# Moving four pairs of split-weight buffers to other addresses modulo 256 bytes

## The chip, the core and the metric

The kernel runs on one core of one Trainium2 chip. The metric is the device time of one execution in microseconds (us). Five engines run their own instruction queues and meet at semaphores: TensorE (matrix products, written PE in the rows; its weight loads are PEld), VectorE (DVE), ScalarE (ACT), GpSimd (POOL) and SyncE (SP), which here only issues DMA transfers. SBUF is the on-chip memory: 128 partitions, each with its own bytes; an address below is the byte offset inside a partition, the same in all partitions. PSUM is the memory into which TensorE writes.

## What is computed

Two transformer blocks, one after the other, each of two layers, on 256 tokens of width 1024, all in float32. Nearly all arithmetic is products of the tokens with weight matrices. Cut to what matters here:

```python
# first block, per layer (DEPTH = 2)
z = rms_norm(x, norm_mix[l]) @ w_in[l]                 # then attention, gated recurrence, convolution
x = x + mix @ w_out[l]
x = x + square(relu(rms_norm(x, norm_mlp[l]) @ w_mlp_in[l])) @ w_mlp_out[l]
# second block, per layer
h = x @ w_in                                           # then linear or dilated attention, memory attention
x = layer_norm(DN_ALPHA * x + concat([mix, mo]) @ w_out[l])
f = peer(x)    # scores of 128 + 128 keys, top 16, 16384 experts: gelu(x . u[e]) * gate, times v[e]
x = layer_norm(DN_ALPHA * x + f)
```

The expert layer is computed densely: all 16384 rows of `u` and `v` are multiplied, and a table of gates, zero for experts that were not chosen, sets what counts.

## The kernel before

**The weights** come as one stream of panels, each 128 partitions x 2048 float32 (1 MB). Panel i uses slot i modulo 4 of four slots. SyncE loads it into `RAW[:, slot]` (L363 and L364). ScalarE rounds it to the float32r type in `HI[slot]` (L447), VectorE subtracts and leaves the rest in `LO[slot]` (L957; in two halves at L1474, and on GpSimd at L1559 for 22 panels). A product of two float32 operands, each split in this way, is then three float32r matmuls: high by high, and the two mixed ones. All of them are made in the helper `three` (L1589, L1590, L1591), with the first operand stationary (a weight load of 128 columns before each matmul) and the second moving. TensorE loads the next matmul's stationary operand while the present one streams its moving operand, so at every moment two reads of SBUF run side by side.

**Which operand moves** differs by stage.

- Most panels ("c" mode in `half`, and `expert_in`) have the weights stationary and the tokens moving: `XH` and `XL`, the tokens' high and low part, 256 columns at a time. In the rows this is `lin<-xh,hi`, `lin<-xl,hi`, `lin<-xh,lo` (the moving operand stands first). 48 such matmuls make a panel. The same form with the memory's tokens is `lin<-memh,hi`.
- The second feed-forward product (`HH`, `HL` stationary, weights moving, 512 columns: `lin<-hi,hh`), the output projection (`lin<-hi,xh`, 512 columns) and `expert_out` (`AH`, `AL` stationary, weights moving, 512 columns: `m<-hi,ah`) have it the other way round. 24 such matmuls make a panel of `expert_out`.

**The expert layer** of each of the two layers of the second block runs 32 panels of `expert_in`, then 32 times one panel of `expert_out` and one of `expert_in`, then 32 panels of `expert_out`. By the count of panels ahead of them, in the alternating part `expert_out` uses slots 1 and 3 and `expert_in` slots 0 and 2, in both layers.

**Where the buffers lie.** The helper `at` hands out SBUF addresses in rising order, each a multiple of 64 bytes. Modulo 256, and with all row and slice steps that TensorE takes being multiples of 512 bytes, this is what the build places:

| tile | before | after |
|---|---|---|
| `HI[0..3]` and `LO[0..3]` | 128 each | 48, 80, 56, 72 |
| `XH`, `XL` | 192 | 0 |
| `HH`, `HL`, `AH`, `AL`, `MEMH`, `MEML` | 128 | 64 |

Before, then, every pair of split-weight buffers lay 64 bytes ahead of the tokens (modulo 256) and exactly level with the feed-forward, expert and memory values.

Of the kernel before, what the change touches and what calls it, by code (L numbers as in the profile page):

```python
# [8 lines left out]
F32R = mybir.dt.float32r  # L9
# [4 lines left out]
AX = mybir.AxisListType  # L14

P = 128
TOK = 256
TT = TOK // P
D = 1024
KT = D // P  # L20
DEPTH = 2
HP = 2048
SLOTS = 4
# [26 lines left out]
UNIT = 4  # L50
UNITS = TOK // UNIT
TABLE_AT = 12
# [3 lines left out]
STORE = 32  # L56
STORES = TOK // STORE
UPS = STORE // UNIT
# [72 lines left out]
def build(nc, stream, x_in, mem_in, const_in, par_in, lb_in, par2_in, wg2_in, mask_in, lev_in, rows_in, sk_in, out):  # L131
    ctx = ExitStack()
    with ctx:
# [8 lines left out]
        cursor = [(nc.sbuf_base + 63) // 64 * 64]  # L142
        end = nc.sbuf_usable_end // 64 * 64

        def at(name, shape, dt=F32, off=None):
            size = int(np.prod(shape[1:])) * (2 if dt == BF16 else 4)
            o = cursor[0] if off is None else off
            if off is None:
                cursor[0] += (size + 63) // 64 * 64
            assert o + size <= end, (name, o + size, end)  # L150
            return nc.alloc_sbuf_tensor_at(name, list(shape), dt, offset=o)

        RAW = at("raw", [P, SLOTS, HP])
        HI = [at(f"hi{i}", [P, HP], F32R) for i in range(SLOTS)]
        LO = [at(f"lo{i}", [P, HP], F32R) for i in range(SLOTS)]
        cursor[0] += 64
        XH = at("xh", [P, KT, TOK], F32R)
        XL = at("xl", [P, KT, TOK], F32R)
        cst0 = cursor[0]
        CST = at("cst", [P, N_CONST])  # L160
        SMALL = at("small", [P, 112])
        X = at("x", [P, TT, D])
        mix0 = cursor[0]
        LBS = at("lbs", [P, 16], off=end - 64)
        PR = at("pr", [P, DEPTH, N_PAR], off=end - 64 - 704)
# [3 lines left out]

        E = at("e", [P, 2, 2 * TOK])  # L170
        F = at("f", [P, 2, 2 * TOK])
# [182 lines left out]
        def _(sp):  # L354
            sp.dma_start(X[:], x_in.rearrange("(t p) d -> p t d", p=P)).then_inc(sem("x_loaded"), 16)
            for i in range(SLOTS):
# [11 lines left out]
            sp.wait_ge(sem("x_final"), 1)  # L368
            sp.dma_start(out.rearrange("(t p) d -> p t d", p=P), X[:]).then_inc(sem("out_stored"), 16)
            sp.wait_ge(sem("out_stored"), 16)  # L370
# [67 lines left out]
        def _(act):  # L438
# [3 lines left out]
            def hi(i, it=0):  # L442

                act.wait_ge(raw_loaded[i % SLOTS], 16 * (i // SLOTS + 1) + it * 16)
                if i >= SLOTS:
                    act.wait_ge(hp_used, i + 1 - SLOTS + it * SLOTS)
                act.activation(HI[i % SLOTS][:], RAW[:, i % SLOTS, :], ACT.Copy).then_inc(hi_ready, 1)  # L447

# [25 lines left out]
            def rms_rows(junk):  # L474
                for tt in range(TT):
                    a.step(act.activation(junk[:, tt, :], X[:, tt, :], ACT.Square, accum_out=SMALL[:, tt:tt + 1]))
                rstd(SMALL[:, 2:4], SMALL[:, 0:2], D, EPS, sem("row_rstd"))
# [139 lines left out]
            for l in range(DEPTH):  # L617
# [176 lines left out]
                act.wait_ge(sem("x_ready"), 2 * l + 2)  # L794
                act.dma_start(x_scr, X[:]).then_inc(sem("x_spilled"), 16)
                act.dma_start(SK[:], sk_in[l]).then_inc(sem("keys_loaded"), 16)
# [81 lines left out]
                for s in range(PAIRS):  # L878
# [8 lines left out]
                    if s == PAIRS - 16:  # L887
                        act.wait_ge(sem("al_ready"), s00 + s)
                        act.dma_start(X[:], x_scr).then_inc(sem("x_back"), 16)
                        act.dma_start(ROWS[:], rows_in[2 * l + 1].partition_broadcast(P)).then_inc(sem("x_back"), 16)  # L890
# [5 lines left out]
        def eight_heads_dve(dve, v, l, between):  # L896
            scale = HEAD ** -0.5

            def head_max(n):
                c = 16 + 8 * (n % 4)  # L900
                dve.wait_ge(sem("sc_done"), 8 * l + n + 1)
                v.step(dve.tensor_reduce(SMALL[:, c:c + 2], SB[n % 3][:].rearrange("p (q k) -> p q k", q=2), AX.X, ALU.max))
                v.step(dve.tensor_scalar(SMALL[:, c + 2:c + 4], SMALL[:, c:c + 2], -scale, None, ALU.mult), sem("nb_ready"))
# [46 lines left out]
        def _(dve):  # L950
# [3 lines left out]
            def lo(i, it=0):  # L954

                dve.wait_ge(hi_ready, i + 1 + it * 4)
                dve.tensor_tensor(LO[i % SLOTS][:], RAW[:, i % SLOTS, :], HI[i % SLOTS][:].bitcast(F32), ALU.subtract).then_inc(lo_ready, 1)  # L957

# [251 lines left out]
            for l in range(DEPTH):  # L1210
# [258 lines left out]
                def lo_part(i, c):  # L1469

                    part = slice(HP // 2 * c, HP // 2 * c + HP // 2)
                    if c == 0:
                        dve.wait_ge(hi_ready, i + 1)
                    ins = dve.tensor_tensor(LO[i % SLOTS][:, part], RAW[:, i % SLOTS, part], HI[i % SLOTS][:, part].bitcast(F32), ALU.subtract)  # L1474
                    if c == 1:
# [42 lines left out]
        def _(pool):  # L1518
# [34 lines left out]
            for l in range(DEPTH):  # L1553
# [3 lines left out]
                for i in range(w0 + 3, d0 + POOL_LO):  # L1557
                    pool.wait_ge(hi_ready, i + 1)
                    pool.tensor_tensor(LO[i % SLOTS][:], RAW[:, i % SLOTS, :], HI[i % SLOTS][:].bitcast(F32), ALU.subtract).then_inc(lo_ready, 1)  # L1559
                for i in range(2):  # L1560
# [9 lines left out]
        def _(pe):  # L1570
# [27 lines left out]
            def half(i, modes, it=0, hh=XH, hl=XL, k0=0, first=True, last=True, between=lambda c: None, inst=None):  # L1598
# [8 lines left out]
                s, b = i % SLOTS, PS[i % 4]  # L1607
                wh, wl = (t[s][:].rearrange("p (k n) -> p k n", k=KT) for t in (HI, LO))
                if modes == "rr":
# [24 lines left out]
            def wide(i, i0, n, hh, hl, k0, first, last, low={}):  # L1634

                pe.wait_ge(lo_ready, i + 1)
                wh, wl = (t[i % SLOTS][:].rearrange("p (k n) -> p k n", k=KT // 2) for t in (HI, LO))
                for tt in range(TT):
# [231 lines left out]
            for l in range(DEPTH):  # L1870
# [137 lines left out]
                else:  # L2008
# [41 lines left out]
                    def out_half(u, tt):  # L2050
# [5 lines left out]
                        if reads_before(j) > 0:  # L2056
                            pe.wait_ge(bank_free[j % 4], reads_before(j))
                        wh, wl = (t[(o + u) % SLOTS][:].rearrange("p (k n) -> p k n", k=KT // 2) for t in (HI, LO))
                        for k in range(KT // 2):
# [281 lines left out]
```

## Time and profile before

| | |
|---|---|
| median of 2 runs | 2750.89 us (2749.39 to 2752.4) |
| the profiled execution: its own time, its span | 2755.33 us, 2753.2 us |
| TensorE busy | 2676.4 us, 97% of the span |
| TensorE weight loads busy (beside the matmuls) | 2435.3 us, 88% |
| VectorE, ScalarE, GpSimd busy | 1707.2 us (62%), 1374.2 us (50%), 191.4 us (7%) |
| mean granted clock of TensorE | 0.993 |
| moved by DMA | 515.99 MB, 187 GB/s over the span |

Busy times of matmuls overlap: a matmul of 256 columns is shown as about 280 ns long, while the next one starts 113 to 120 ns after it. The pace of TensorE is therefore read from starts: the time from the first start to the last in a stretch, divided by the number of steps between them. The text calls that the gap. A granted clock of 1.00 is TensorE's level of 2.4 GHz, 0.50 that of 1.2 GHz.

### The profile page before, as it was taken

Reading aid. Unit: us, or ns where it says so; the run is one execution under the profiler, and the core shown is the slowest. Engines: PE = TensorE matmul, PEld = TensorE weight load, DVE = VectorE, ACT = ScalarE, POOL = GpSimd, SP = SyncE. Lnnn points to the kernel's source line nnn. Section 1 sums busy time; section 2 is a strip of 40 time slices with the busy share of each in tenths; the row PEclk is TensorE's granted clock in tenths of the full one; section 3 lists DMA queues with packets and bytes.
Section 4 is the critical chain, followed back from the end, with each engine's and each line's share of the span. In section 5 each row is a group of like instructions: output and inputs, shape, how many; then the busy total and the mean of one; then the engine's idle time right before and its main releaser. Section 6 shows DMA issues by size and latency. Waiting matters only on the chain.

```text
span 2753.2 us, 45677 instructions
## 1 busy us (share of the span) xinstructions
PE 2676.4 (97%) x18520; PEld 2435.3 (88%) x18520; DVE 1707.2 (62%) x2680; ACT 1374.2 (50%) x1713; POOL 191.4 (7%) x130
## 2 busy tenths in 40 slices
PE   8989999899999999999999999999999999999997
PEld 7869889699898999999999888988999999999886
DVE  5646556465455899745555565566899645555665
ACT  5555443654354568644444444444568544444442
POOL 0210000400001600000000000002500000000000
PEclk9999999999999999999999999999999999999999
DMA  5315552155535436756565675524356755565672
GB/s 217 108 66 213 188 213 93 62 187 189 186 135 192 152 135 248 287 196 222 200 225 199 234 270 198 188 77 144 135 183 245 274 200 214 206 221 211 231 263 87
DMA packets 74411, 515.99 MB, mean 187 GB/s; under 512 B 8272, under 2 KB 8544, under 8 KB 18592
## 3 DMA queue, kind: packets, MB, share of 16 engines
q1 hardware_dynamic: 58576, 424.70, 43.3%
q0 software_dynamic: 10208, 43.45, 4.5%
q10 hardware_dynamic: 5488, 45.91, 4.0%
q8 instruction: 96, 1.57, 0.2%
q14 instruction: 43, 0.35, 0.0%
HBM read 474.19 MB, written 39.85 MB: 187 GB/s over the span
## 4 chain that ended last, share of the span: by engine, by line
PE 87%; DVE 9%; ACT 2%; issue 1%; DMA 1%; POOL 1%; ACTq 0%; DVEq 0%; POOLq 0%
PE lin L1589 17%; PE lin L1591 17%; PE lin L1590 17%; PE m L1589 9%; PE m L1591 8%; PE m L1590 8%; PE m L2126 4%; DVE lo L957 1%; PE m L1708 1%; POOL w L1531 1%; PE m L1729 1%; PE m L2025 0%; PE m L2105 0%; PE m L1741 0%; DVE x L1188 0%
## 5 line engine op out<-in xcount | busy, mean ns | idle before, releaser
L957 DVE TENSOR_TENSOR lo<-raw,hi 128x2048 fp32r<-128x2048 f32 x357 | 818.0, 2297 | 657.7 <-ACT hi L447 656.6
L447 ACT ACTIVATE hi<-raw 128x2048 fp32r<-128x2048 f32 x403 | 769.3, 1912 | 482.7 <-PE m L1591 342.8
L1589 PE MATMUL lin<-xh,hi 128*128 128x256 f32 x3376 | 964.6, 286 | 14.7 <-DVE lo L957 7.3
L1590 PE MATMUL lin<-xl,hi 128*128 128x256 f32 x3376 | 944.0, 280 | 0.0
L1591 PE MATMUL lin<-xh,lo 128*128 128x256 f32 x3376 | 944.0, 280 | 0.0
L1589 PEld LDWEIGHTS lin<-xh,hi 128*128 128x128 f32 x3376 | 636.5, 189 | 23.7 <-DVE lo L957 8.8
L1590 PEld LDWEIGHTS lin<-xl,hi 128*128 128x128 f32 x3376 | 635.7, 188 | 3.6 <-issue 1.0
L1591 PEld LDWEIGHTS lin<-xh,lo 128*128 128x128 f32 x3376 | 635.9, 188 | 0.0
L1589 PE MATMUL m<-hi,ah 128*128 128x512 f32 x1024 | 400.4, 391 | 0.0
L1591 PE MATMUL m<-hi,al 128*128 128x512 f32 x1024 | 399.0, 390 | 0.0
L1590 PE MATMUL m<-lo,ah 128*128 128x512 f32 x1024 | 398.2, 389 | 0.0
L819 ACT ACTIVATE h<-lin 128x512 f32<-128x512 f32 x128 | 76.3, 596 | 344.5 <-PE lin L1591 322.4
L1591 PEld LDWEIGHTS m<-hi,al 128*128 128x128 f32 x1024 | 192.2, 188 | 41.9
L1589 PEld LDWEIGHTS m<-hi,ah 128*128 128x128 f32 x1024 | 192.2, 188 | 37.9 <-DVE al L1467 0.7
L1590 PEld LDWEIGHTS m<-lo,ah 128*128 128x128 f32 x1024 | 192.3, 188 | 37.8
L2126 PE MATMUL m<-ob,oa 128*128 128x128 f32 x1024 | 135.4, 275 | 0.1
L2126 PEld LDWEIGHTS m<-ob,oa 128*128 128x128 f32 x1024 | 124.8, 191 | 1.0 <-issue 0.3
L1565 POOL DMA_DIRECT2D g<-gate_table x32 | 28.4, 887 | 1381.9 <-DVE h L1462 996.4
L1559 POOL TENSOR_TENSOR lo<-raw,hi 128x2048 fp32r<-128x2048 f32 x22 | 101.5, 4614 | 329.0 <-DVE lo L957 282.7
L1589 PE MATMUL lin<-hi,xh 128*128 128x256 f32 (+2 forms) x336 | 111.5, 332 | 3.1 <-DVE xl L972 2.0
L1451 DVE TENSOR_SCALAR ob<-cst,pb,pf 128x128 f32<-128x128 f32 x384 | 109.5, 342 | 0.0
L1590 PE MATMUL lin<-lo,xh 128*128 128x256 f32 (+2 forms) x336 | 109.2, 325 | 0.0
(358 smaller groups left out, 2935.2 us busy)
## 6 DMA issues: line engine op xcount, KB each, us to landing
raw<-stream SPq DMA_DIRECT2D x403, 1024.0 KB, 4.8
gate_table<-stg ACTq DMA_DIRECT2D x16, 2048.0 KB, 10.7
g<-gate_table POOLq DMA_DIRECT2D x32, 1024.0 KB, 8.2
rows<-rows ACTq DMA_DIRECT2D x4, 1024.0 KB, 6.9
memh<-mem_turned_scratch POOLq DMA_DIRECT2D x3, 1024.0 KB, 5.3
meml<-mem_turned_scratch POOLq DMA_DIRECT2D x3, 1024.0 KB, 8.9
x_scratch<-x ACTq DMA_DIRECT2D x2, 1024.0 KB, 4.2
x<-x_scratch ACTq DMA_DIRECT2D x2, 1024.0 KB, 6.8
```

The costliest lines, as they stand in the source:

```text
L447: act.activation(HI[i % SLOTS][:], RAW[:, i % SLOTS, :], ACT.Copy).then_inc(hi_ready, 1)
L819: act.activation(H[:, s % AHEAD, :], PS[s % 4][:], ACT.Gelu).then_inc(sem("ge_ready"), 1)
L957: dve.tensor_tensor(LO[i % SLOTS][:], RAW[:, i % SLOTS, :], HI[i % SLOTS][:].bitcast(F32), ALU.subtract).then_inc(lo_ready, 1)
L1451: ins = dve.tensor_scalar(ob[:, j, :], cst("iota"), PB[:, 1, t + j:t + j + 1], PF[:, t + j:t + j + 1], ALU.is_equal, ALU.mult)
L1531: ins = pool.tensor_tensor(sums, sums, tap_product(i), ALU.add)
L1559: pool.tensor_tensor(LO[i % SLOTS][:], RAW[:, i % SLOTS, :], HI[i % SLOTS][:].bitcast(F32), ALU.subtract).then_inc(lo_ready, 1)
L1565: pool.dma_start(G[c % 2][:].rearrange("p g b t -> p g (b t)"), tab[l][:, :, GB * STORE * c:GB * STORE * c + GB * STORE].rearrange("g a x ...
L1589: pe.matmul(out_, ah, bh, start=first, stop=False, **kw)
L1590: pe.matmul(out_, ah, bl, start=False, stop=False, **kw)
L1591: return pe.matmul(out_, al, bh, start=False, stop=last, **kw)
L1708: last[j] = pe.matmul(to[:, 64 * tt:64 * tt + 64].rearrange("p (b m) -> p b m", m=m), KS[o, d, t], halves(QS[o, d, t], m)[:, :, 1 - d, :], ...
L2126: ins = pe.matmul(M[k % 4][:, KEYS * t:KEYS * t + KEYS], oa[:, t, :], ob[:, t, :], start=True, stop=True)
```

## The change

No instruction is added, removed, moved or resized: both programs have the same 16209 instructions in the same order on each engine. Only addresses in SBUF differ. The split-weight buffers are allocated inside a region that begins at a multiple of 256 bytes; each gets an offset of its own (`HI_OFF`, `LO_OFF`), and since the allocator takes multiples of 32 bytes only, the tile is made 8 elements longer and a slice cuts the remaining bytes off its front. `HI_PLACE` orders the slots in the region by rising offset, so that none overlaps. The tokens then begin at 0 modulo 256, and everything from `mix0` on (the feed-forward, expert and memory values among it) at 64.

```diff
+LINE = 256
+HI_OFF = [48, 80, 56, 72]
+HI_PLACE = [0, 3, 1, 2]
+LO_OFF = [48, 80, 56, 72]
+LO_PLACE = [0, 3, 1, 2]
...
-        HI = [at(f"hi{i}", [P, HP], F32R) for i in range(SLOTS)]
-        LO = [at(f"lo{i}", [P, HP], F32R) for i in range(SLOTS)]
-        cursor[0] += 64
+        base = (cursor[0] + LINE - 1) // LINE * LINE
+        HI = [at(f"hi{i}", [P, HP + 8], F32R, off=base + 4 * HP * HI_PLACE[i] + HI_OFF[i] // 32 * 32)[:, HI_OFF[i] % 32 // 4:HI_OFF[i] % 32 // 4 + HP] for i in range(SLOTS)]
+        base += 4 * HP * SLOTS + LINE
+        LO = [at(f"lo{i}", [P, HP + 8], F32R, off=base + 4 * HP * LO_PLACE[i] + LO_OFF[i] // 32 * 32)[:, LO_OFF[i] % 32 // 4:LO_OFF[i] % 32 // 4 + HP] for i in range(SLOTS)]
+        cursor[0] = base + 4 * HP * SLOTS + LINE
         XH = at("xh", [P, KT, TOK], F32R)
         XL = at("xl", [P, KT, TOK], F32R)
...
         X = at("x", [P, TT, D])
+        cursor[0] = (cursor[0] + LINE - 1) // LINE * LINE + 64
         mix0 = cursor[0]
```

After it, slots 0 to 3 lie 48, 80, 56 and 72 bytes behind the tokens, and -16, +16, -8 and +8 bytes behind the feed-forward, expert and memory values.

## Rows read from the trace of the kernel before

**Rows 1.** The page: busy time, share of the span, instructions of each engine.

```profile
PE 2676.4 (97%) x18520; PEld 2435.3 (88%) x18520; DVE 1707.2 (62%) x2680; ACT 1374.2 (50%) x1713; POOL 191.4 (7%) x130
```

**Rows 2.** The page: the chain that ended last, by engine.

```profile
PE 87%; DVE 9%; ACT 2%; issue 1%; DMA 1%; POOL 1%; ACTq 0%; DVEq 0%; POOLq 0%
```

**Rows 3.** The costliest groups by shape: count | busy us, mean ns | idle before.

```profile
L1589 PE MATMUL lin<-xh,hi 128*128 128x256 f32 x3376 | 964.6, 286 | 14.7 <-DVE lo L957 7.3 <-DMA sk<-keys 4.9 <-DVE xl L972 1.2
L1589 PE MATMUL m<-hi,ah 128*128 128x512 f32 x1024 | 400.4, 391 | 0.0
L1589 PE MATMUL lin<-hi,hh 128*128 128x512 f32 x256 | 99.6, 389 | 0.0
L1589 PE MATMUL lin<-hi,xh 128*128 128x256 f32 x176 | 51.0, 290 | 2.0 <-DVE xl L972 2.0
L1589 PE MATMUL lin<-hi,xh 128*128 128x512 f32 x128 | 51.8, 405 | 1.1 <-ACT mix L769 0.5 <-DVE xl L1309 0.4
```

**Rows 4.** Waits in 1190 to 1500 us: who for whom, us, times, longest.

```profile
DVE lo L957 <- ACT hi L447: 150.0, 55, 5.7
ACT hi L447 <- PE m L1591: 76.9, 28, 6.2
```

**Rows 5.** The alternating part by windows: busy of each engine, clock, DMA share.

```profile
1197.00:1497.00 300.00, 300.00 (x1941) 273.74 (x1941) 155.72 (x108) 130.56 (x108) 6.19 (x7) 1.00 0.60 213
```

**Rows 6.** Timeline, tokens moving, feed-forward: 96 steps from first to last.

```profile
219.82 0.28 PE L1590 MATMUL lin<-xl,hi 128*128 128x256 f32 x1
...
231.12 0.28 PE L1590 MATMUL lin<-xl,hi 128*128 128x256 f32 x1
```

**Rows 7.** Timeline, tokens moving, first input projection: 126 steps.

```profile
29.86 0.28 PE L1591 MATMUL lin<-xh,lo 128*128 128x256 f32 x1
...
44.15 0.28 PE L1591 MATMUL lin<-xh,lo 128*128 128x256 f32 x1
```

**Rows 8.** Timeline, memory's tokens moving: 27 steps.

```profile
195.38 0.28 PE L1591 MATMUL lin<-memh,lo 128*128 128x256 f32 x1
...
198.62 0.28 PE L1591 MATMUL lin<-memh,lo 128*128 128x256 f32 x1
```

**Rows 9.** Timeline, weights moving past feed-forward values: 51 steps.

```profile
299.93 0.39 PE L1590 MATMUL lin<-lo,hh 128*128 128x512 f32 x1
...
311.49 0.39 PE L1590 MATMUL lin<-lo,hh 128*128 128x512 f32 x1
```

**Rows 10.** Timeline, weights moving past tokens, 512 columns: 42 steps.

```profile
853.01 0.39 PE L1589 MATMUL lin<-hi,xh 128*128 128x512 f32 x1
...
862.81 0.39 PE L1589 MATMUL lin<-hi,xh 128*128 128x512 f32 x1
```

**Rows 11.** Timeline, one pair of expert panels: 48 steps, then 24.

```profile
1192.00 0.28 PE L1589 MATMUL lin<-xh,hi 128*128 128x256 f32 x1
...
1197.66 0.40 PE L1589 MATMUL m<-hi,ah 128*128 128x512 f32 x1
...
1203.13 0.28 PE L1589 MATMUL lin<-xh,hi 128*128 128x256 f32 x1
```

**Rows 12.** Timeline, float32 operations that don't use the split buffers.

```profile
18.60 1.91 PE L1584 MATMUL m<-cst,xs 128*128 128x128 f32 x16
...
123.66 3.62 PE L1815 MATMUL lin<-cst 128*128 128x256 f32 x16
```

**Rows 13.** Windows (TensorE alone) and timeline at the lower clock: 10 steps.

```profile
976.20:978.20 2.00, 2.00 (x11) 0.50 0.92 385
...
976.20 0.41 PE L1591 MATMUL lin<-xh,lo 128*128 128x256 f32 x1
...
978.34 0.41 PE L1589 MATMUL lin<-xh,hi 128*128 128x256 f32 x1
```

**Rows 14.** Operations reading UP from 4n bytes behind its start: ns min/median/max.

```profile
L1763 PE MATMUL lin<-up,dg x124: 377/379/484, 111.1 to 513.3; 128*128 128x256 f32 x124
L525 ACT ACTIVATE eg<-up,pr x32: 492/502/520, 111.6 to 513.0; 128x256 f32<-128x256 f32 x32
```

## The prediction

> **What bounds the kernel now.** I read the page first: TensorE is busy for 97% of the span [rows 1] and makes up 87% of the chain that ended last [rows 2]. The groups by shape come next, because they say which kinds of matmul fill that time [rows 3]. Each row there stands for one of three lines with the same count. So 3 x 3376 = 10128 matmuls of 256 columns have tokens moving past stationary weights, 3 x 1024 = 3072 of 512 columns have weights moving past expert values, 768 past feed-forward values and 384 past tokens, and 528 of 256 columns past tokens; 192 more have the memory's tokens. The waits say who has slack: in the alternating part of the expert layer VectorE waits for ScalarE and ScalarE waits for TensorE, 76.9 us in 300 [rows 4], while the window row has TensorE busy for all of the 300 us, VectorE for 156 and ScalarE for 131, with the DMA engines at 0.60 [rows 5]. Nothing but TensorE's own pace sets the end there.
>
> The pace is read from starts, and it is not one number. All of the following stretches are at the full granted clock. Tokens moving: 11.30 us over 96 steps, a gap of 117.7 ns [rows 6], but 14.29 us over 126 steps, 113.4 ns, in the input projection [rows 7]. The memory's tokens, level with the weights modulo 256: 3.24 us over 27 steps, 120.0 ns [rows 8]. Weights moving, 512 columns: 11.56 us over 51 steps, 226.7 ns, past feed-forward values, which are level with them [rows 9]; 9.80 us over 42 steps, 233.3 ns, past tokens, 64 bytes away [rows 10]. One pair of expert panels takes 5.66 us for 48 steps (117.9 ns) and 5.47 us for 24 (227.9 ns) [rows 11].
>
> What would it be without any disturbance? The nearest rows are float32 operations that don't touch the split buffers. 16 transposes, each with a weight load of 128 columns, take 1.91 us less the last one's shown 0.27, so 15 steps at 109.3 ns; 16 matmuls that stream for as long as 512 float32r columns take 3.62 less 0.38 us, so 15 steps at 216 ns [rows 12]. At half the clock ten float32r matmuls of 256 columns take 2.14 us, 214 ns each [rows 13], which at the full clock would be 107. So the gaps above hold 4 to 11 ns (256 columns) and 11 to 17 ns (512 columns) that belong to neither the streaming nor the load. They are absent at the lower clock (256 columns at 1.2 GHz are 213.3 ns). They are also stepped: 113.3, 120.0, 226.7 and 233.3 ns are 17, 18, 34 and 35 times 6.67 ns, and 117.8 is one of the first and two of the second. I read them as two reads of SBUF, the moving and the stationary one, that now and then want the same thing at the same time. That they depend on the relative address is made likely by rows 9 against rows 10, same shape, other distance. That something else matters too is shown by rows 6 against rows 7, same shape, same distance, 4.4 ns apart.
>
> A rule of the Trainium skill speaks against this. "SBUF — State Buffer", section "Who interferes with whom", says that TensorE and ScalarE never wait on anyone at SBUF, each having ports of its own, and TensorE two. By that rule the addresses cannot matter and the time would stay at 2751 us. The trace doesn't agree as far as the gaps of rows 6 to 10 go, though none of them proves that an address is the cause.
>
> **The change, part by part.** It adds and removes no instruction. All it can do is alter what existing ones take.
>
> *Start addresses off 64 bytes.* ScalarE writes and VectorE reads and writes tiles that now begin 16, 24, 8 or 16 bytes past a multiple of 32. The nearest rows are operations that read UP at 4n bytes behind its start, n from 0 to 30: the ScalarE one takes 492 to 520 ns, the matmul 377 ns at least and 379 in the median [rows 14]. I take 0. Were all of ScalarE's and VectorE's operations 6% slower, as 520 against 492 would allow, that would be 8 and 9 us in 300, and their idle time there (169 and 144 us in rows 5) hides it. With that cover gone and every panel handed from one to the other in series, it would be at most 17 us in 300, 6% of the time.
>
> The Trainium skill, "Advanced Engine Details and Errata", section "SBUF Cachelines", has lines of 16 bytes and asks for at least two hits in each. The new offsets are multiples of 8 bytes, so two float32 fall into the first and the last line; by this rule too the misalignment costs nothing, and an offset of 4 or 12 bytes would have cost something.
>
> *Distance to the tokens.* It goes from 64 ahead to 48, 80, 56, 72 behind. The trace has no such distance. Bounds from rows: below, 109.3 ns a matmul (rows 12), above, 120.0 (rows 8). Of the 10128, about 576 are at 113.4 now (the input projections of both layers and the shared projection are stretches like rows 7), the other 9552 at 117.8. The lower end gives 9552 x 8.5 + 576 x 4.1 = 84 us less, the upper end 9552 x 2.2 + 576 x 6.6 = 25 us more. I take the middle of the two paces that this shape shows beside the tokens, 115.6: four different distances should spread the panels over both. That is 9552 x 2.2 = 21 us less, and 1 us more for the 576.
>
> *Distance to expert and feed-forward values.* From level to 16 or 8 bytes either way. Bounds: 216 ns (rows 12) and 233.3 (rows 10), against 227.9 for 3072 and 226.7 for 768. The lower end gives 37 + 8 = 45 us less, the upper 17 + 5 = 22 us more. The new distance is nearest to the level rows 9 and 11, so I take no change.
>
> *The 384 matmuls of 512 columns past tokens* at 233.3 have at most 384 x 17.3 = 7 us to give; I take 1. The 528 + 192 others are worth at most 5 us; I take 0.
>
> Sum: 2755.3 (the profiled execution's own time) - 21 + 1 - 0 - 1 = 2734. The median of the runs lies 4.4 us below that execution, which makes **2730 us**. All lower ends together give 84 + 45 + 7 + 5 = 141 us less, about 2610; all upper ends 47 us more, about 2798.
>
> **The rivals.**
>
> *B, the coincidence breaks.* Everything before lay at whole multiples of 64 bytes, so the two reads of SBUF kept the same step relative to each other. Distances of 8 and 16 bytes could take that away. If each matmul then fell back by one step to the lowest one seen or implied (113.3 for 256 columns, 33 x 6.67 = 220.0 for 512), the gain is 9552 x 4.5 + 3072 x 7.9 + 768 x 6.7 + 384 x 13.3 = 43 + 24 + 5 + 5 = 77 us: 2674. For it: rows 7 show that 113.3 is reachable with the very same instructions. Against: rows 9 and 11 have no lower pace anywhere, and in rows 7 the distance was 64 as well.
>
> *C, a step more.* The shape with tokens moving gets one more step of 6.67 ns than now: 10128 x 6.67 = 68 us, 2819. For it: the order of the two tiles is turned round (weights now behind, as only the shape of rows 10 had it from the moving side), and rows 10 are the worst pace in the trace. Against: no stretch of 256 columns exceeds 120. It decides the sign at 2% when the mean gap of these 10128 passes 117.6 + 55/10.128 = 123 ns.
>
> *D, the distance is not what matters.* Rows 6 and 7 differ at the same distance, so it may be the moment at which a stretch begins that sets its pace. Then nothing changes: 2751. The same holds if the skill's rule is right for a reason that I don't see.
>
> **How the numbers follow.** A, the mixture, 0.42; B 0.26; C 0.18; D 0.14. The forecast is A's. A's own range is 2705 to 2798, from all panels with tokens moving at 113.3 and nothing else to all upper ends. B reaches from 2705 down to the lower ends, with about 0.08 below 2650; C from 2790 up, with about 0.10 above 2805. Range: 2650 to 2805. What can be told from no change is about 2%, 55 us, so 2696 and 2806 are the borders: faster takes B and a little of A, 0.28; slower takes most of C, 0.18 with the rest of the upper tail; within 2% 0.54.
>
> **What would show it.** In the changed profile, the same stretches give the gap. A is right if stretches with tokens moving split into slots at about 113 and about 118 to 120, and `m<-hi,ah` stays within 2 ns of 228. B is right if the alternating part's pair takes less than 48 x 113.4 + 24 x 220 = 10.7 us instead of 11.13, C if it takes more than 11.4, D if every stretch of rows 6 to 11 repeats to 0.5 ns. The busy time of VectorE and of ScalarE in the alternating part should keep 156 and 131 us in 300 within 1%, but for a change of pace; if it doesn't, the misalignment costs something after all. The prediction would be wrong if a distance of less than 64 bytes opened a regime that no row here has, in either direction, above all since the share of slots differs by stage: in the alternating part slots 0 and 2 meet the tokens and 1 and 3 the expert values.

## The result, and the profile after

The changed kernel takes 2777.93 us (median of 2 runs, 2775.03 and 2780.83) against 2750.89 us before: a ratio of 1.009, interval 1.007 to 1.011, so 19 to 30 us slower. Forecast were 2730 us: the wrong direction, inside the range. The profiled execution is the one of 2775.03 us, 19.7 us longer than that of before. First the page and the groups by shape of the changed kernel (its lines are 8 further down, so L1589 to L1591 are now L1597 to L1599).

```profile
PE 2699.2 (97%) x18520; PEld 2444.6 (88%) x18520; DVE 1706.0 (62%) x2680; ACT 1374.4 (50%) x1713; POOL 181.6 (7%) x130
...
PE 87%; DVE 8%; ACT 1%; issue 1%; POOL 1%; DMA 1%; ACTq 0%; POOLq 0%; DVEq 0%
```

```profile
L965 DVE TENSOR_TENSOR lo<-raw,hi 128x2048 fp32r<-128x2048 f32 x357 | 818.1, 2297 | 680.3 <-ACT hi L455 679.2
L455 ACT ACTIVATE hi<-raw 128x2048 fp32r<-128x2048 f32 x403 | 769.5, 1912 | 502.2 <-PE m L1599 357.9 <-PE lin L1599 125.6 <-issue 12.7
...
L1597 PE MATMUL lin<-xh,hi 128*128 128x256 f32 x3376 | 967.5, 287 | 13.8 <-DVE lo L965 6.6 <-DMA sk<-keys 4.9 <-DVE xl L980 1.2
L1597 PE MATMUL m<-hi,ah 128*128 128x512 f32 x1024 | 405.5, 396 | 0.0
```

Against [rows 1, 3]: TensorE is busy 22.8 us longer, and the 512-column groups carry most of it (400.4 to 405.5 us for one line of three, while the far larger group with tokens moving went from 964.6 to 967.5). The two groups that write nearly all of the moved buffers did not change; of before they read:

```profile
L957 DVE TENSOR_TENSOR lo<-raw,hi 128x2048 fp32r<-128x2048 f32 x357 | 818.0, 2297 | 657.7 <-ACT hi L447 656.6
L447 ACT ACTIVATE hi<-raw 128x2048 fp32r<-128x2048 f32 x403 | 769.3, 1912 | 482.7 <-PE m L1591 342.8 <-PE lin L1591 121.3 <-issue 12.5
```

(GpSimd writes `LO` for 22 panels; its operation went from 4614 to 4175 ns, so it at least did not lose. Its times in a profile are rough.)

In the alternating part TensorE still has no idle time (against [rows 5]; here the window of the changed kernel), and does 1926 matmuls in 300 us instead of 1941:

```profile
1197.00:1497.00 300.00, 300.00 (x1926) 271.87 (x1925) 154.79 (x107) 129.15 (x108) 6.19 (x7) 1.00 0.60 210
```

Now the pace. A panel of the four slots is a run of 24 or 48 matmuls, and slots are used in turn, so a gap can be read for each slot. In all that follows, the gap is taken from the end of a panel's first third to its last matmul, 15 steps for 512 columns and 31 for 256; starts are printed to 10 ns, so a row pair is good to 0.7 and 0.3 ns. The tables give the gap that most panels of a slot show; single panels differ, mostly the first or last of a stretch. Timeline of the changed kernel, past feed-forward values: slot 0 (16 bytes behind them), then slot 1 (16 ahead):

```profile
299.39 0.40 PE L1599 MATMUL lin<-hi,hl 128*128 128x512 f32 x1
...
302.94 0.40 PE L1599 MATMUL lin<-hi,hl 128*128 128x512 f32 x1
...
305.03 0.39 PE L1599 MATMUL lin<-hi,hl 128*128 128x512 f32 x1
...
308.50 0.39 PE L1599 MATMUL lin<-hi,hl 128*128 128x512 f32 x1
```

That is 3.55 / 15 = 237 and 3.47 / 15 = 231 ns, where [rows 9] have 226.7. Tokens moving, slot 1 (80 bytes), in the input projection, which answers [rows 7], and in the feed-forward part, which answers [rows 6]: 3.68 / 31 = 118.7 ns in both.

```profile
27.63 0.28 PE L1598 MATMUL lin<-xl,hi 128*128 128x256 f32 x1
...
31.31 0.28 PE L1599 MATMUL lin<-xh,lo 128*128 128x256 f32 x1
...
214.38 0.28 PE L1598 MATMUL lin<-xl,hi 128*128 128x256 f32 x1
...
218.06 0.28 PE L1599 MATMUL lin<-xh,lo 128*128 128x256 f32 x1
```

A pair of expert panels, against [rows 11]: 5.66 us for the 48 (117.9 ns, as before) and 5.58 us for the 24 (232.5 instead of 227.9), 11.24 us together instead of 11.13.

```profile
1195.31 0.28 PE L1597 MATMUL lin<-xh,hi 128*128 128x256 f32 x1
...
1200.97 0.41 PE L1597 MATMUL m<-hi,ah 128*128 128x512 f32 x1
...
1206.55 0.28 PE L1597 MATMUL lin<-xh,hi 128*128 128x256 f32 x1
```

All slots, gaps in ns:

| shape | before | slot 0 | slot 1 | slot 2 | slot 3 |
|---|---|---|---|---|---|
| weights ahead of x by | -64 | 48 | 80 | 56 | 72 |
| tokens moving, 256 | 117.8, in places 113.3 | 117.9, five panels 123.5 | 118.7 | 117.9, alternating 117.5 | 118.4 |
| weights past tokens, 512 | 233.3 | 233.3 | 231.1 | 232.4 | 235.5 |
| weights ahead of values by | 0 | -16 | 16 | -8 | 8 |
| past feed-forward values, 512 | 226.7 | 236.5, one panel 226.7 | 231.8 | 231.4 | 233.3 |
| past expert values, 512 | 226.7 | 236.5, two panels 233.3 | 231.8 | 231.4 | 232.5 alternating, 233.3 after |

("Ahead by d" means here: the start address modulo 256 is larger by d. It is the diff's sign, and the one used from here on.) Summed over the 403 panels, each from its first start to the next start on TensorE after its last, in us:

| panels | before | after | difference |
|---|---|---|---|
| 160 with 512 columns past feed-forward and expert values, 3840 matmuls | 875.3 | 896.5 | +21.2 |
| 47 of the input projections, mix stages and shared projection | 322.6 | 328.6 | +6.0 |
| 44 of expert-in ahead of the alternating part, from the eleventh of each layer | 358.9 | 360.5 | +1.6 |
| 32 of feed-forward up | 181.4 | 182.0 | +0.6 |
| 64 of expert-in in the alternating part | 362.0 | 361.6 | -0.4 |
| 20 of the output projections and the memory | 116.8 | 115.8 | -1.0 |
| 36: in each layer the 8 panels of the expert layer's query projection and the first 10 of expert-in, with their waits | 218.5 | 214.2 | -4.4 |
| all | 2435.6 | 2459.3 | +23.7 |

The other 4.0 us between +23.7 and the +19.7 of the span lie ahead of the first panel and between panels, in work of other shapes and in waits.

The row of -4.4 us is no gain in pace. 3.0 us of it are the first query panel of each layer (7.29 and 7.30 us before, 5.78 and 5.79 after). TensorE waits there before and after, and nearly as long; but before, its granted clock then fell to 0.50 (1.2 GHz), and after it stayed at 1.00 (2.4 GHz). Before, both layers:

```profile
883.53 0.51 PE L1589 MATMUL lin<-xh,hi 128*128 128x256 f32 x1 [2.29 <-DMA sk<-keys]
...
884.00:886.00 2.00, 2.00 (x12) 0.50 0.08 21
...
1903.50 0.39 PE L1589 MATMUL lin<-xh,hi 128*128 128x256 f32 x1 [2.62 <-DMA sk<-keys]
...
1904.00:1906.00 2.00, 2.00 (x13) 0.56 0.00 0
```

After, both layers:

```profile
888.02 0.39 PE L1597 MATMUL lin<-xh,hi 128*128 128x256 f32 x1 [2.26 <-DMA sk<-keys]
...
1916.69 0.39 PE L1597 MATMUL lin<-xh,hi 128*128 128x256 f32 x1 [2.61 <-DMA sk<-keys]
```

Another 0.9 us in each layer are the three panels around a wait for VectorE further on (2.59 us before in both layers, 1.67 and 1.69 after). In the first layer the clock fell after this wait too, in the window 976 to 978, which is [rows 13]. That fall cost nothing that can be seen: the three panels took 21.57 us before in the first layer and 21.58 in the second, where the clock stayed at 1.00. Before:

```profile
974.27 0.39 PE L1589 MATMUL lin<-xh,hi 128*128 128x256 f32 x1 [2.59 <-DVE lo L957]
...
976.00:978.00 2.00, 2.00 (x11) 0.50 0.88 365
```

After:

```profile
976.58 0.39 PE L1597 MATMUL lin<-xh,hi 128*128 128x256 f32 x1 [1.67 <-DVE lo L965]
...
976.00:978.00 2.00, 1.42 (x12) 1.00 0.22 25
```

So in these two executions falls of the clock hide a part of what the change costs.

### The profile page after: what moved, and what is told of

It reads as the page before. It is cut to its first block, busy times and chain, and to the rows that moved or that the text cites. A ratio compares the mean times of both kernels' runs of the same rounds, so it can differ in the third digit from the quotient of the medians.

```text
span 2772.9 us, 45677 instructions
## 1 busy us (share of the span) xinstructions
PE 2699.2 (97%) x18520; PEld 2444.6 (88%) x18520; DVE 1706.0 (62%) x2680; ACT 1374.4 (50%) x1713; POOL 181.6 (7%) x130
## 4 chain that ended last, share of the span: by engine, by line
PE 87%; DVE 8%; ACT 1%; issue 1%; POOL 1%; DMA 1%; ACTq 0%; POOLq 0%; DVEq 0%
PE lin L1597 17%; PE lin L1599 17%; PE lin L1598 17%; PE m L1597 9%; PE m L1599 9%; PE m L1598 9%; PE m L2134 4%; DVE lo L965 2%; PE m L1716 1%; POOL w L1539 1%; PE m L1737 1%; PE m L2113 0%; PE m L2033 0%; PE lin L1771 0%; PE m L1749 0%
## 5 line engine op out<-in xcount | busy, mean ns | idle before, releaser
L965 DVE TENSOR_TENSOR lo<-raw,hi 128x2048 fp32r<-128x2048 f32 x357 | 818.1, 2297 | 680.3 <-ACT hi L455 679.2
L455 ACT ACTIVATE hi<-raw 128x2048 fp32r<-128x2048 f32 x403 | 769.5, 1912 | 502.2 <-PE m L1599 357.9
L1597 PE MATMUL lin<-xh,hi 128*128 128x256 f32 x3376 | 967.5, 287 | 13.8 <-DVE lo L965 6.6
L1599 PE MATMUL lin<-xh,lo 128*128 128x256 f32 x3376 | 948.2, 281 | 0.0
L1597 PEld LDWEIGHTS lin<-xh,hi 128*128 128x128 f32 x3376 | 636.6, 189 | 23.3 <-DVE lo L965 8.2
L1599 PEld LDWEIGHTS lin<-xh,lo 128*128 128x128 f32 x3376 | 636.0, 188 | 0.0
L1597 PE MATMUL m<-hi,ah 128*128 128x512 f32 x1024 | 405.5, 396 | 0.0
L1598 PE MATMUL m<-lo,ah 128*128 128x512 f32 x1024 | 404.6, 395 | 0.0
L1599 PE MATMUL m<-hi,al 128*128 128x512 f32 x1024 | 404.0, 395 | 0.0
L1599 PEld LDWEIGHTS m<-hi,al 128*128 128x128 f32 x1024 | 193.7, 189 | 45.0
L1597 PEld LDWEIGHTS m<-hi,ah 128*128 128x128 f32 x1024 | 192.7, 188 | 42.7 <-DVE al L1475 0.5
L1597 PE MATMUL lin<-hi,xh 128*128 128x256 f32 (+2 forms) x336 | 111.7, 332 | 3.1 <-DVE xl L980 2.0
L1567 POOL TENSOR_TENSOR lo<-raw,hi 128x2048 fp32r<-128x2048 f32 x22 | 91.8, 4175 | 338.0 <-DVE lo L965 286.4
## 6 DMA issues: line engine op xcount, KB each, us to landing
gate_table<-stg ACTq DMA_DIRECT2D x16, 2048.0 KB, 10.7
```

The costliest lines, as they stand in the source:

```text
L1597: pe.matmul(out_, ah, bh, start=first, stop=False, **kw)
L1598: pe.matmul(out_, ah, bl, start=False, stop=False, **kw)
L1599: return pe.matmul(out_, al, bh, start=False, stop=last, **kw)
```

## The experiments

All are the changed kernel with other numbers for the places, so no instruction is added or removed. In it x begins at 0 modulo 256 and the feed-forward, expert and memory values at 64. Runs with several executions are given as a ratio to the kernel before, run beside them (medians 2753.5, 2754.5 and 2753.3 us); of the others one execution is given, and for them the gaps count, not the total.

### The four slots at one place

```diff
-HI_OFF = [48, 80, 56, 72]
+HI_OFF = [64, 64, 64, 64]      # e1_all_64; LO_OFF the same
+HI_OFF = [192, 192, 192, 192]  # e2_all_192; LO_OFF the same, and
-        cursor[0] = (cursor[0] + LINE - 1) // LINE * LINE + 64
+        cursor[0] = (cursor[0] + LINE - 1) // LINE * LINE + 192
```

Level with the values and 64 ahead of x:

> All four pairs 64 bytes behind the tokens and level with the feed-forward and expert values, by the changed kernel's allocator (nothing of the computation is left out). Theory L (the distance between the moving and the stationary read counts, and level is cheapest for 512 columns): the 512-column matmuls against feed-forward and expert values go back from 231 to 236 ns to 226.7, worth 3840 x 5.8 = 22 us, so about 2753 us. Theory S (what costs is the turned sign, weights behind the tokens instead of ahead): 512 columns stay at 231 or more and the time stays near 2775.

The distances of the kernel before, in the changed kernel's layout:

> The changed kernel's allocator with the distances of the kernel before: all four pairs at 192 modulo 256, tokens at 0, feed-forward and expert values at 192. If only distances modulo 256 count, every gap of before comes back (117.8, 113.3, 226.7, 233.3 ns) and the time is that of before within 0.3%, 2743 to 2759 us. If the absolute place counts, some gap differs by a step of several ns and the time by over 8 us.

e1: 2740.76 us (6 runs), ratio 0.9963 [0.9948, 0.9977]. e2: 2752.47 us (10 runs), ratio 0.9996 [0.9984, 1.0007]. In e2 the gaps of before are back (117.8, 113.3 in the same stages but for single panels, 226.7, 233.5), so what the change costs comes with its offsets, not with the new region or the extra bytes. The order of the slots in memory is that of before in e2; e8 below keeps the order of the change, and its slots at 64 have 226.7 as in e1. In e1 the past-values gap is 226.7 in all slots, weights past tokens take 228.9 instead of 233.3, and tokens moving 113.3 in the feed-forward part; in the alternating part they stay at 117.8. What was expected of the level values came in full; the time of 2753 us that was expected with it did not, it is 12 us lower. Against before, feed-forward up takes 6.6 us less in all, the 44 later expert-in panels ahead of the alternating part 5.4, and the 512-column panels past values 2.4, at the hand-over from one kind of panel to the other (their gap is the same 226.7). Timeline of e1: feed-forward up in slot 0, 3.52 / 31 = 113.5 ns, then an alternating pair, 117.7 ns and 226.7:

```profile
209.13 0.28 PE L1598 MATMUL lin<-xl,hi 128*128 128x256 f32 x1
...
212.65 0.28 PE L1599 MATMUL lin<-xh,lo 128*128 128x256 f32 x1
...
1184.17 0.28 PE L1597 MATMUL lin<-xh,hi 128*128 128x256 f32 x1
...
1189.82 0.39 PE L1597 MATMUL m<-hi,ah 128*128 128x512 f32 x1
...
1195.26 0.28 PE L1597 MATMUL lin<-xh,hi 128*128 128x256 f32 x1
```

### The values moved, the slots left

```diff
-        AH = [at(f"ah{i}", [P, 512], F32R) for i in range(2)]
+        AH = [at(f"ah{i}", [P, 520], F32R, off=cursor[0] + 2048 * i)[:, 4:4 + 512] for i in range(2)]
```

and AL likewise: the expert values lie at 80 instead of 64, the four slots as in the change.

> The changed kernel with the expert values AH and AL alone moved 16 bytes on, to 80 modulo 256. Slot 1 is then level with them, slot 3 is 8 bytes ahead, slots 0 and 2 are 32 and 24 ahead. Theory L: in the alternating part slot 1 falls from 231.8 to 226.7 ns, slot 3 comes from 233 (8 behind) to about 231.4 (what slot 2 showed at 8 ahead), and the feed-forward panels, untouched, stay at 231 to 236. Theory S (a start off a multiple of 64 bytes costs by itself): nothing falls, slot 1 stays at 231.8 or rises.

One execution, 2773.83 us. The feed-forward panels, whose values didn't move, keep 236.5, 231.8, 231.4, 233.3. The expert panels change: slot 0 (48 against 80) 226.7, slot 1 (80 against 80, level) 230.0, slot 2 (56) 234.3, slot 3 (72) 232.1 to 233.3. Expected by theory L were 226.7 for slot 1 and about 231.4 for slot 3; slot 1 fell, but not so far, and slot 3 did not. Timeline of e3, slot 1 then slot 0, 3.45 / 15 = 230.0 and 3.40 / 15 = 226.7 ns (lines one further down):

```profile
1204.41 0.39 PE L1600 MATMUL m<-hi,al 128*128 128x512 f32 x1
...
1207.86 0.39 PE L1600 MATMUL m<-hi,al 128*128 128x512 f32 x1
...
1557.78 0.39 PE L1600 MATMUL m<-hi,al 128*128 128x512 f32 x1
...
1561.18 0.39 PE L1600 MATMUL m<-hi,al 128*128 128x512 f32 x1
```

Moving only the stationary side changes the gap by up to 9.8 ns, so it is the two addresses together. But level is not enough (230.0 at 80 against 80, 226.7 at 64 against 64): the place itself counts as well.

### Scans of the distance

Each of the four slots gets its own distance, so one kernel gives four points for each shape.

```diff
+HI_OFF = [0, 32, 96, 128]      # e4
+HI_OFF = [64, 68, 72, 76]      # e5
+HI_OFF = [160, 192, 224, 16]   # e6
+HI_OFF = [60, 76, 92, 140]     # e12
```

LO_OFF is the same each time, and the two lists of places put the slots in an order in which they don't overlap.

> A scan: slots 0 to 3 lie 0, 32, 96 and 128 bytes behind the tokens, so -64, -32, +32 and +64 bytes behind the feed-forward and expert values. Theory L: for 512 columns -64 gives 233.3 ns as the output projection of before did, and all four lie above 226.7; with tokens moving, 0 gives 120.0 as the memory's tokens did. A rival (any whole multiple of 64 is cheap, what lies between is dear): slots 0 and 3 are below slots 1 and 2 in both shapes.

> A scan in steps of 4 bytes: slots 0 to 3 lie 64, 68, 72 and 76 bytes behind the tokens, 0, 4, 8 and 12 behind the feed-forward and expert values. Theory G (it is a matter of where a start lies within 16 bytes: the Trainium skill, Advanced Engine Details and Errata, section SBUF Cachelines, asks for two hits in a line of 16 bytes): slots 1 and 3, whose first or last line holds a single value, are slower than slot 2, by several ns per matmul where the weights move. Theory L (distance from the level alone): the 512-column gap in feed-forward panels rises steadily or in steps from 226.7 (slot 0) to 233.2 (slot 2, as in the changed kernel) with nothing special at 4 and 12.

> A scan of the distances not seen yet: slots 0 to 3 lie 160, 192, 224 and 16 bytes behind the tokens, 96, 128, 160 and -48 behind the feed-forward and expert values. If whole multiples of 64 are favoured in both shapes, slot 1 (192 and 128) has 117.8 ns with tokens moving, as before, and under 233 with 512 columns, and the other three 118 or more and 233 or more. If 64 bytes behind the tokens is only one good distance among several, one of the other slots shows 113 to 116 ns.

> A scan of starts at 12 bytes past a multiple of 16: slots 0 to 3 lie 60, 76, 92 and 140 bytes behind the tokens, -4, 12, 28 and 76 behind the feed-forward and expert values. If the good pace of e5's slot 3 comes from the 12 bytes past a line of 16, all four have about 113.4 with tokens moving and 229 with 512 columns. If it comes from the distance, slot 1 alone has them.

One execution each: 2784.54, 2767.16, 2782.75 and 2759.87 us. The gaps, with those of e1, e2 and the change; distances are modulo 256, "values" are those of feed-forward and experts:

| distance | 512, weights past values | 512, weights past tokens | 256, tokens moving |
|---|---|---|---|
| 0 | 226.7 | 226.7 | 120.0 |
| 4 | 236.9 | | |
| 8 | 233.3, in places 232.5 | | |
| 12 | 228.9 | | |
| 16 | 231.8 | 231.8 to 232.0 | 118.4 |
| 28 | 228.4 | | |
| 32 | 233.3 | 233.3 | 118.4 |
| 48 | | 233.3 | 117.9, a few panels 123.5 |
| 56 | | 231.0 to 232.5 | 117.5 to 117.9 |
| 60 | | 228.3 | 119.5 to 119.8 |
| 64 | 228.9 | 228.9, in places 233.3 | 113.3 or 117.8 |
| 68 | | 237.8 to 240.0 | 118.4 |
| 72 | | 234.4 to 235.5 | 118.4 |
| 76 | 229.0 | 229.0 to 229.9 | 113.4, in places 120.0 |
| 80 | | 231.1 | 118.7 |
| 92 | | 230.4 to 232.0 | 118.3 |
| 96 | 233.3 | 233.3 | 118.6, in places 117.3 |
| 128 | 232.2 | 232.2, once 233.6 | 118.7 |
| 140 | | 231.1 | 116.5 or 120.0 |
| 160 | 234.3 | 234.3 to 234.5 | 120.1 |
| 192 (-64) | 233.5 | 233.3 | 117.8, in places 113.3 |
| 208 (-48) | 234.7, in the alternating part 229.9 | | |
| 224 (-32) | 233.4 | 233.3 | 116.6 or 117.8 |
| 240 (-16) | 236.5, in places 226.7 or 233.3 | | |
| 248 (-8) | 231.4 | | |
| 252 (-4) | 229.9 | | |

The second and third column come from different tiles at different places (x at 0, the values at 64) and agree within 0.2 ns in most panels at nine of the ten distances that both have (at 76 they are up to 0.9 apart): with both places moved on by 64, the gap stays the same. So for 512 columns the distance modulo 256 sets the gap in most panels, as long as the stationary tile starts at a multiple of 64; e3, with that tile at 80, shows that a move of both by 16 changes it (-32: 226.7 there, 233.4 here). It is not the whole rule for 512 columns either: the same distance with the same tiles gives 234.7 ns in feed-forward down and 229.9 in all alternating panels at -48 (e6), and 228.9 or 233.3 at 64 past tokens (e1). What picks between such two was not found.

In e4 what theory L expected came (at -64 of the values 233.5, nothing at or below 226.7 past them, 120.0 with tokens moving at 0). Its rival falls: whole multiples of 64 are not the cheap ones of both shapes: in e4, with tokens moving, slots 0 and 3 (0 and 128) take 120.0 and 118.7 ns and slots 1 and 2 (32 and 96) 118.4 and 118.6. In e6 slot 1 (192 and 128) has 117.8 and 232.2 as expected by that idea, but slot 2 (224) with tokens moving is no slower. Timeline of e4, slot 0 past feed-forward values (distance -64), 3.50 / 15 = 233 ns, and the same slot past tokens (distance 0), 3.40 / 15 = 226.7 ns:

```profile
298.59 0.40 PE L1599 MATMUL lin<-hi,hl 128*128 128x512 f32 x1
...
302.09 0.39 PE L1599 MATMUL lin<-hi,hl 128*128 128x512 f32 x1
...
552.64 0.39 PE L1599 MATMUL lin<-hi,xl 128*128 128x512 f32 x1
...
556.04 0.39 PE L1599 MATMUL lin<-hi,xl 128*128 128x512 f32 x1
```

Timeline of e5, past feed-forward values, slot 1 (4 bytes) 3.55 / 15 = 237 ns, and slot 3 (12 bytes) 3.44 / 15 = 229 ns:

```profile
307.85 0.40 PE L1599 MATMUL lin<-hi,hl 128*128 128x512 f32 x1
...
311.40 0.40 PE L1599 MATMUL lin<-hi,hl 128*128 128x512 f32 x1
...
319.09 0.39 PE L1599 MATMUL lin<-hi,hl 128*128 128x512 f32 x1
...
322.53 0.39 PE L1599 MATMUL lin<-hi,hl 128*128 128x512 f32 x1
```

Of theory G in e5 half came: 4 bytes are bad, 12 are not. Theory L, a steady rise from 0 to 8 bytes, fails. Places 12 past a multiple of 16 are also what e12 was for: its four slots, at distances -4, 12, 28 and 76 from the values, take 229.9, 228.9, 228.4 and 229.0 ns, although 28 lies between 16 and 32, which take 231.8 and 233.3. Past the values, then, the distance hardly counts at such a place. Past the tokens it still does: the same four slots, at 60, 76, 92 and 140, take 228.3, 229.8, 230.4 to 232.0 and 231.1. For tokens moving only 76, 64 and -64 ever reach 113.3, so there it is the distance of e5's slot 3 and not its 12 bytes.

### What sets 113.3 or 117.8

```diff
+HI_OFF = [64, 64, 64, 64]      # e7, and the expert values at 0 instead of 64
+HI_OFF = [64, 80, 64, 64]      # e8
+HI_OFF = [96, 96, 96, 96]      # e11, and x and all values 32 further as well
```

> As e1 (all pairs at 64), but the expert values AH and AL at 0 modulo 256, so the pairs are 64 behind them. The 512-column gap in expert panels should then be the 228.9 ns that this distance gave in the output projections of e1, against 226.7: 3072 x 2.2 = 7 us more. The question is the pace of the panels between them, 117.8 ns in e1's alternating part although 113.3 in its feed-forward part at the same distance. If a stretch inherits its pace from the matmuls ahead of it, the panels between may fall to 113.3: 3072 x 4.5 = 14 us less, 2734 us in all; if they stay at 117.8, 2748 us.

> As e1, but slot 1 alone at 80. If each panel's pace is set by its own slot alone, slot 1 has 118.7 and 231.8 ns and the three others keep e1's 113.3 (feed-forward, tokens moving) and 226.7: 4 x 48 x 2 x 5.4 + 24 x (8 + 32 + 16) x 5.1 = 9 us more than e1 in feed-forward and expert_out panels. If a stretch hands its pace on, one slot off the 64 bytes also pulls slot 2, which follows it, from 113.3 to 117.8 or more.

> As e1, but the pairs, the tokens and the feed-forward and expert values all 32 bytes further on (96, 32, 96 modulo 256). If only distances count, every gap of e1 comes back (226.7, 228.9, 113.3 and 117.8 ns in the same stages) and the time is 2740. If the place of a start within 64 bytes counts as well, as e3 suggests (slot 1 level with the expert values, both at 80, took 229.9 instead of 226.7), then the level pairs leave 226.7.

e7: 2745.31 us (7 runs), ratio 0.9968 [0.9953, 0.9983]. The expert panels, now 64 from their values, take 228.9 ns, as expected and as in the table; tokens moving in the alternating part stay at 117.8, which was hoped otherwise. Its input projections and its second feed-forward part are at 117.8 too, where e1 has 113.3, although only the expert values were moved, which those panels don't touch. e8, one execution, 2749.15 us: slot 1 takes 118.7 and 231.5 ns, the other slots 226.7, and in the feed-forward parts 113.3 but for the first panel of slot 0 in each. In the second input projection, however, slots 2 and 3 are at 117.8, where e1 has 113.4. In the alternating part it is the other way round: slot 2, whose turn comes behind slot 1's panel of 231.5 ns, falls to 113.3, while slot 0, behind slot 3's panel of 226.7, stays at 117.8. A slower panel ahead isn't the whole of it: behind panels of 228.9 ns the same distance of 64 gives 113.3 in e5 (slot 0, all but the first alternating panel of each layer) and 117.8 in e7. Timeline of e8, slot 2 then slot 0, 3.51 / 31 = 113.2 and 3.65 / 31 = 117.7 ns:

```profile
1202.95 0.28 PE L1598 MATMUL lin<-xl,hi 128*128 128x256 f32 x1
...
1206.46 0.28 PE L1599 MATMUL lin<-xh,lo 128*128 128x256 f32 x1
...
1213.91 0.28 PE L1598 MATMUL lin<-xl,hi 128*128 128x256 f32 x1
...
1217.56 0.28 PE L1599 MATMUL lin<-xh,lo 128*128 128x256 f32 x1
```

e11, one execution, 2744.61 us: 226.7 and 228.9 return as in e1 (but for two slots of the first output projection, at 233.3), and so does 113.3 in the first feed-forward part, but the second feed-forward part is at 117.8, where e1 has 113.3. Timeline of e11, slot 0, first and second part, 3.51 and 3.65 us for 31 steps:

```profile
208.91 0.28 PE L1598 MATMUL lin<-xl,hi 128*128 128x256 f32 x1
...
212.42 0.28 PE L1599 MATMUL lin<-xh,lo 128*128 128x256 f32 x1
...
572.26 0.28 PE L1598 MATMUL lin<-xl,hi 128*128 128x256 f32 x1
...
575.91 0.28 PE L1599 MATMUL lin<-xh,lo 128*128 128x256 f32 x1
```

The same code with the same distance runs at either pace and keeps it for 16 panels. So at distance 64 there are two stable paces, and these addresses alone don't say which one a stretch takes. In [rows 6, 7] it was the same, at -64. e7 and e8 fit the idea that what came ahead picks it; that is not shown, and since each of these traces is of one execution, it is open too whether another execution would pick the same.

### The best places

```diff
-HI_OFF = [48, 80, 56, 72]
-HI_PLACE = [0, 3, 1, 2]
+HI_OFF = [76, 64, 76, 64]      # e9
+HI_PLACE = [2, 0, 3, 1]        # e9
+HI_OFF = [76, 76, 76, 76]      # e10
+HI_PLACE = [0, 1, 2, 3]        # e10
```

LO_OFF and LO_PLACE are the same. In the alternating part slots 0 and 2 meet the tokens, where 76 gives 113.4, and slots 1 and 3 the expert values, where level gives 226.7.

> A version meant to beat both kernels: slots 0 and 2 at 76 bytes behind the tokens, slots 1 and 3 at 64. In the alternating part of the expert layer slots 1 and 3 are level with the expert values (226.7 ns), and slots 0 and 2 have the tokens moving at the distance at which e5 showed 113.3 to 113.6 ns whatever came ahead. Against e1: 3072 x (117.8 - 113.4) = 13.5 us less in the alternating part, about 4 us less in other panels with tokens moving, and 1536 / 2 + 384 = 1152 matmuls of 512 columns at 228.9 instead of 226.7, 2.5 us more. So about 2740 - 15 = 2726 us. A rival (the pace depends on how the panel ahead ended, and 226.7 at level hands on 117.8): slots 0 and 2 stay at 117.8 in the alternating part and the time is that of e1 or a little more.

> All pairs 76 bytes behind the tokens, 12 behind the feed-forward and expert values. By e5's slot 3: tokens moving 113.3 to 114 ns in nearly all panels (some 35 us less than before), 512 columns 228.9 ns (3840 x 1.8 = 7 us more than before), so about 2725 us. If e5's slot 3 was fast only because of the slots beside it, tokens moving falls back to 117.8 and the time is 2755.

e9: 2725.73 us (4 runs), ratio 0.9894 [0.9875, 0.9912], faster than both kernels, and what was expected (2726). e10: 2730.45 us (4 runs), ratio 0.9916 [0.9891, 0.994], 5 us above what was expected. The two intervals overlap, so which of the two is the better isn't settled. Page and an alternating pair of e9: 5.44 us for 48 steps (113.3 ns), 5.46 us for 24 (227.5), 10.90 us together instead of 11.13.

```profile
PE 2647.3 (97%) x18520; PEld 2405.3 (88%) x18520; DVE 1705.9 (63%) x2680; ACT 1373.6 (50%) x1713; POOL 191.7 (7%) x130
```

```profile
1183.61 0.28 PE L1597 MATMUL lin<-xh,hi 128*128 128x256 f32 x1
...
1189.05 0.39 PE L1597 MATMUL m<-hi,ah 128*128 128x512 f32 x1
...
1194.51 0.28 PE L1597 MATMUL lin<-xh,hi 128*128 128x256 f32 x1
```

Where its 27.6 us come from: the alternating expert-in panels take 174.2 us a layer instead of 181.0 (-13.6), feed-forward up 87.4 instead of 90.7 (-6.6), the 44 later expert-in panels ahead of the alternating part -5.5; the panels at 76 past values cost 228.9 instead of 226.7 ns (+3.7 in feed-forward down and the last expert part); the others are small: -1.4 in the alternating expert-out panels, -1.5 in the input projections, mix stages and shared projection, and -2.3 in the 36 query and first expert-in panels. e10 has 113.3 in nearly all stages with tokens moving, and pays 228.9 to 229.9 where the weights move 512 columns.

## Why the prediction was wrong

**What bounds the kernel** was read rightly. TensorE's pace is the whole effect: TensorE busy +22.8 us, its idle time within the span -3.1 us, span +19.7 us.

**Misaligned starts cost nothing**: held. 2297 and 1912 ns before and after, and 2298 and 1912 in e5, where two slots start 4 and 12 bytes past a multiple of 16. That an offset of 4 or 12 bytes would have cost these engines something, as the prediction added, is therefore not borne out. VectorE and ScalarE are busy for 154.8 and 129.2 us in 300, 0.6% and 1.1% less, with the pace of the whole part 0.8% slower.

**"The new distance is nearest to the level rows 9 and 11, so I take no change"**: this is the step that failed. The term for the expert and feed-forward values was put at 0, and it measured +21.2 us. Distances of 8 and 16 bytes are not near level at all; they cost 4.7 to 9.8 ns, and slot 0 (236.5) lies beyond the bound named as the upper end (233.3). The error was to interpolate in bytes between two measured points. The scan shows no smooth curve: 226.7, 236.9, 233.3, 228.9, 231.8 at 0, 4, 8, 12, 16. The size of the upper end (17 + 5 = 22 us) agrees with 21.2 by chance: slots 1 and 2 are below 233.3 and slot 0 above.

**"I take the middle of the two paces"** for tokens moving, 21 us less and 1 more: failed as well. No panel came to 113.3; all four slots lie at 117.5 to 118.7 (123.5 in five panels of slot 0). The 576 that were at 113.4 lost it (+2.8 us, +1 forecast; the last 240 of them are the input projection of the second block's first layer, not the shared projection, as the prediction has it). The rest gained nothing: +0.6 in feed-forward up, +1.6 in the 44 expert-in panels and -0.4 in the alternating part; the -4.4 of the 36 others is clock and waits. These two steps together are the miss in direction: -20 us was forecast where about 6 us more came, and 0 where 21.2 came. That a better place exists was right: it is 76, or 64 with luck, and the change has neither.

**Weights past tokens**: -1 us forecast, -0.8 measured, 0.7 of it in the first panel of the first layer, which before began at the lower clock (0.50 in the window 168 to 170, after 1.00), so right by luck; the pace gained nothing. The four gaps spread over 231.1 to 235.5 about the old 233.3. **The 528 + 192 others**, put at 0, took 1.4 us more.

**The checks named** decided it: `m<-hi,ah` at 232.5 (the mean gap of the expert_out panel shown, of slot 1) is more than 2 ns from 228, and stretches with tokens moving don't split into about 113 and 118, so A falls; the pair of 11.24 us is between B's 10.7 and C's 11.4, so both fall. **B** comes true in neither half: nothing reached 220, and where 113.3 is reached (e9, e10) it is not by breaking a coincidence, since 76 works and 48, 56, 68, 72 and 80 don't. **D** falls by e1 and e4, which change the gaps by the distances alone, and by e2, which brings them back. It is half right for 256 columns: at distance 64 something other than these addresses picks the pace. The Trainium skill, "SBUF — State Buffer", section "Who interferes with whom", says that TensorE never waits on anyone. By it e1 to e12 would all take the time of before; they range from 2725.7 to 2784.5 us with the same instructions, so what the prediction drew from it, that addresses cannot matter, is contradicted. Whether it is TensorE's two reads of SBUF that wait on each other is not shown. Against other engines' accesses no run here tested it.

**What stays open.** The two reads, moving and stationary, are the only ones whose addresses the runs changed in a systematic way, and moving either side acts (e3, e7 the stationary, e1 the moving one); at 1.2 GHz the extra time is absent [rows 13]. That they collide in SBUF fits all of this, but no run shows a collision. The rule behind the scan, and what picks 113.3 or 117.8 at distance 64, were not found. Nor was it tested why the clock fell before and not after behind waits of the same length.

## What to carry to other kernels

If TensorE is busy throughout and its gap between starts exceeds the columns' own time by some nanoseconds, vary the start addresses of the moving and the stationary tile modulo 256; it adds no instruction and moved this kernel between 1.1% faster and 1.1% slower. Measure each distance: give the rotating buffers different ones, read the gap for each slot from one profile, and trust no interpolation between them, not even over 4 bytes. Choose for each slot by the operand that it mostly meets. Compare the granted clock row by row before a sum of panels is put down to pace.

## What the hardware showed that had not been expected

- The gap of back-to-back float32r matmuls depends on the start addresses of the two SBUF operands, mostly on their distance modulo 256: 226.7 to 240.0 ns for 512 columns, 113.3 to 120.1 for 256 in nearly all panels, with 4 bytes from level worth 10 ns and 12 bytes worth 2. Level is best for 512 columns (226.7) and among the worst for 256 (120.0).
- Sign counts: past the values 228.9 ns at 64, 233.5 at -64.
- The same code at the same distance has two stable paces, 113.3 and 117.8 ns (e11); for 512 columns too there are such pairs (234.7 and 229.9 at -48, e6). With slot 1 at 231.5 instead of 226.7 ns the panels behind it ran at the faster pace (e8).
- After a wait of 2.3 to 2.6 us the granted clock fell to 0.50 in one kernel and stayed at 1.00 in the other, at the same place of the program.
- ScalarE and VectorE writing tiles that start 4, 8, 12 or 16 bytes off lose nothing: 1912 and 2297 to 2298 ns.
